# GpSimd's pooling operations taken in pairs behind VectorE's combinations

## The chip, the cores and the metric

The kernel runs on one core of one Trainium2 chip. The metric is device time in microseconds (us) of one execution, the median of several runs. TensorE's granted clock was 0.997 of full speed over the profiled execution.

## The reference: what is computed

One layer of a hybrid block over 1,024 latent tokens and 256 context tokens, width 1,024. Three branches read the normed, modulated input and are merged by gates; a SwiGLU feed-forward part follows. Two of the branches matter here.

```python
def diff_attention(q, k, v, lam, g_sub, lam_init):      # 4 heads, 8 blocks of 128 queries, 1,280 keys
    s = einsum('bqhsd,bkhsd->bhsqk', qblk, k) * scale    # two score maps, s = 0 and 1
    p = softmax(s)
    a = p[:, :, 0] - lam * p[:, :, 1]                    # the combination
    return einsum('bhqk,bkhe->bqhe', a, v)

def multiscale_pool(u, w_pool, pool_scale):              # 4 groups of 128 channels, windows 2, 4, 8, 16
    pooled = window_sum(u) / count - u                   # centred mean over the window
    return einsum('bngc,gcd->bngd', pooled, w_pool) * pool_scale
```

## The kernel before

The program is one block in which each engine has its own queue of instructions, written out by hand; order between engines comes from semaphores alone. The stages are: input products, differential attention with the pooling beside it (function `diff`), windowed attention (`window`), the merge, the output projection, the feed-forward part. All DMAs are issued from SyncE's queue, in the order in which they are written.

**Differential attention.** 4 heads of 8 tiles make 32 tiles. TensorE works in steps: in step i it computes the two score maps of tile i, turns tile i-2 of the combined map (10 transposes, L1246), and multiplies tile i-3 with the values (L1252, 10 products, 20 records in the trace). VectorE does in step i the two maxima of tile i from PSUM (L1353), then the combination of tile i-1 (L1368: `a = e1 * c1 + e0`, 128x1280, both inputs in SBUF), then two small operations. Each combination raises `a_ready`, which starts at 2, so `a_ready` reaches t+3 with the combination of tile t. TensorE's turn of tile t waits for `a_ready` t+3. ScalarE does the exponentials and copies out of PSUM.

**The heads' buffers.** Queries, keys, swapped keys and values of a head lie in one of two sets of buffers. Seven DMAs load a head (`load_head`, L1054 to L1057: 4 of 640 KB for keys, 2 of 512 KB for queries, each to 64 partitions, and 640 KB of values). The first score matmul of a head (step 8, 16, 24) waits until all seven have landed. Head 2 may be loaded when the products of tile 7 are done (`av_done` 8), head 3 when those of tile 15 are (`av_done` 16).

**The pooling.** GpSimd goes through four groups. For each it waits for its `u` and its counts (two DMAs, `u_in`), does 1, 2, 3 or 4 sums (L1196), a product with the reciprocal counts (L1199), a subtraction of `u` (L1200), raises `u_used`, and writes the high part (L1202, a cast) and the low part (L1203). That is 26 operations of about 1,024 columns, each waiting for the one before. Then it does 16 "pieces" of another sum (L1212 to L1215: a product, two halvings, a last sum), and each raises `piece_used`. Three pieces are in the buffers at a time. Before piece 6 it clears semaphores of the stages behind it. The window stage begins only when `piece_used` is 7, and ScalarE's and VectorE's second copy there waits for `piece_used` 16.

**SyncE's queue** has in this order (L1140 to L1183): head 1; constants; group 0 and pieces 0 to 2; for each further group g a wait for `u_used` g and its two loads; a wait for `av_done` 8 and head 2; two transfers into `stage`; pieces 3 to 5, each behind a wait for `piece_used` 1 to 3; a wait for `av_done` 16 and head 3; pieces 6 to 11, the last behind `piece_used` 9; a wait for `av_done` 24 and the keys and queries of the window stage; pieces 12 to 15.

Of the kernel before, what the change touches and what calls it, by code (L numbers as in the profile page):

```python
# [1080 lines left out]
def diff(nc, sem, block, banks, io, keep):  # L1081
# [7 lines left out]
    with ExitStack() as ctx:  # L1089
# [28 lines left out]
        a_ready, av_done, o_ready, sq_done, dve = sem("da_a"), sem("da_av"), sem("da_o"), sem("da_sq"), sem("da_dve")  # L1118
# [66 lines left out]
        @block.gpsimd  # L1185
        def _(pool):
            pool.wait_ge(*products_end)
            ch = Chain(pool, pool_step)
            ch.did(pool.memset(upad[:, 0:PAD], 0.0))
            ch.link(pool.memset(upad[:, PAD + SEQ:], 0.0))  # L1190
            for g, w in enumerate(POOL_WINDOWS):
                pool.wait_ge(u_in, 32 * (g + 1))
                src, width, step, i = upad, WW, 1, 0
                while step < w:
                    dst = win[i]
                    ch.link(pool.tensor_tensor(dst[:, 0:width - step], src[:, 0:width - step], src[:, step:width], ALU.add))  # L1196
                    src, width, step, i = dst, width - step, 2 * step, 1 - i
                other = win[i]
                ch.link(pool.tensor_tensor(other[:, 0:SEQ], src[:, PAD - w // 2:PAD - w // 2 + SEQ], inv[:], ALU.mult))  # L1199
                ch.link(pool.tensor_tensor(other[:, 0:SEQ], other[:, 0:SEQ], upad[:, PAD:PAD + SEQ], ALU.subtract))  # L1200
                pool.sem_inc(u_used, 1)
                ch.link(pool.tensor_copy(pooled_hi[:, g, :], other[:, 0:SEQ]))  # L1202
                ch.link(pool.tensor_tensor(pooled_lo[:, g, :], other[:, 0:SEQ], pooled_hi[:, g, :].bitcast(F32), ALU.subtract))  # L1203
            silu_x = keep["silu_x"]
            pool.wait_ge(*keep["last_gate"])
            for n in range(PIECES):
                out, piece = keep["late_rows"][:, n * P:(n + 1) * P], late_w[n % RING_P]
                pool.wait_ge(piece_in[n % RING_P], 16 * (n // RING_P + 1))
                if n == 6:
                    pool.wait_ge(av_done, 2 * TL)  # L1210
                    nc.clear_and_free_semaphores(keep["past"])
                ch.link(pool.tensor_tensor(piece[:], piece[:], silu_x[:].unsqueeze(2).to_broadcast([P, KC, P]), ALU.mult))  # L1212
                for k in (4, 2):
                    ch.link(pool.tensor_tensor(piece[:, 0:k, :], piece[:, 0:k, :], piece[:, k:2 * k, :], ALU.add))
                pool.tensor_tensor(out, piece[:, 0, :], piece[:, 1, :], ALU.add).then_inc(piece_used, 1)  # L1215

        @block.tensor
        def _(pe):
# [36 lines left out]
            def step(i):  # L1255
                t = i - LAG_TURN
                if i < TILES:
                    scores(i, 0)
                if 0 <= t < TILES:
                    pe.wait_ge(a_ready, t + 3)  # L1260
                    turn(t, i, "low")
                if i < TILES:
                    scores(i, 1)
                if 0 <= t < TILES:
                    turn(t, i, "high")
                    bank = turn(t, i, "last")
                elif t >= TILES:
                    _, bank = use(i, "last")
                if t >= 1:
                    for what in RING:  # L1270
                        b, used = slot(i - 1, what)
                        pe.wait_ge(free[b], used + 2)
                    products(t - 1, bank).then_inc(av_done, 1)
# [2012 lines left out]
```

## Time and profile before

| | us |
|---|---|
| median of 3 runs | 1798.11 (1797.95 to 1799.56) |
| the profiled execution's own time | 1797.41 |
| its span, first to last instruction | 1795.6 |
| differential attention, first score to the window stage's first | about 535 to 725 |

The profile names a line of the kernel for each instruction. A row of a timeline gives the start and the duration in microseconds, then the engine, the line, the operation and its tiles; in brackets stands how long the engine sat idle before it, and what ended that. SPq is SyncE's queue of DMA issues. For a DMA, the time to landing counts from the start of its issue.

### The profile page before, as it was taken

The page shows a single profiled execution, that of the slowest core. Times are in us where ns is not written, and L with a number is a line of the kernel's source. Part 1 is how long each engine was busy: PE and PEld are TensorE (multiplying, and loading weights), DVE is VectorE, ACT ScalarE, POOL GpSimd, SP SyncE. Part 2 cuts the span into 40 slices and gives each one's busy share as a digit, 9 for nine tenths or more (in the row PEclk, how much of TensorE's full clock was granted, in tenths as well). Part 3 has the DMA queues.
Part 4 walks back from the last instruction along what each step waited for, and adds up shares of the span by engine and source line. Part 5 has one row for each costly group of instructions (what it writes and reads, how often), then busy time and mean ns, then how long its engine had stood idle before and what let it go on. Part 6 is the DMA issues. An engine that isn't in the chain of part 4 may idle for free. (4 is left out here: it accounts for less than half of the span.)

```text
span 1795.6 us, 25730 instructions
## 1 busy us (share of the span) xinstructions
PE 1742.4 (97%) x9180; PEld 1482.6 (83%) x9180; DVE 1228.7 (68%) x1719; ACT 805.7 (45%) x1580; POOL 755.7 (42%) x464
## 2 busy tenths in 40 slices
PE   8999999999998999999999999999999999999998
PEld 6997888888877899888888878778888888888886
DVE  3528688879948999677743366876556556476767
ACT  3435343434637788655530045733333333344453
POOL 0307678776534877520022241455555555400000
PEclk9999999999999999999999999999999999999999
DMA  8333233435777566412024332223323323386734
GB/s 312 118 101 125 111 117 153 162 132 188 258 194 181 137 164 180 115 32 71 1 103 154 131 141 95 94 94 105 117 93 105 130 103 106 126 273 203 257 107 176
DMA packets 98376, 249.86 MB, mean 139 GB/s; under 512 B 12258, under 2 KB 25954, under 8 KB 98147
## 3 DMA queue, kind: packets, MB, share of 16 engines
q1 hardware_dynamic: 98274, 248.52, 41.6%
q8 instruction: 63, 1.03, 0.2%
q14 instruction: 39, 0.31, 0.1%
HBM read 183.07 MB, written 65.41 MB: 138 GB/s over the span
## 5 line engine op out<-in xcount | busy, mean ns | idle before, releaser
L729 POOL TENSOR_TENSOR ring<-raw_w,ring 128x512 fp32r<-128x512 f32 x120 | 187.0, 1576 | 138.7 <-ACT ring L600 138.6
L78 PE MATMUL psum<-h_hi,ring 128*128 128x512 f32 x400 | 156.5, 391 | 2.6 <-ACT z L646 2.0
L79 PE MATMUL psum<-h_lo,ring 128*128 128x512 f32 x400 | 156.3, 391 | 0.0
L80 PE MATMUL psum<-h_hi,ring 128*128 128x512 f32 x400 | 156.1, 390 | 0.0
L78 PE MATMUL psum<-u_slot 128*128 128x512 f32 x308 | 120.4, 391 | 1.0 <-DVE u_slot L2898 0.9
L80 PE MATMUL psum<-u_slot 128*128 128x512 f32 x308 | 120.1, 390 | 0.0
L79 PE MATMUL psum<-u_slot 128*128 128x512 f32 x308 | 119.9, 389 | 0.0
L600 ACT ACTIVATE ring<-raw_w 128x512 fp32r<-128x512 f32 x120 | 72.6, 625 | 100.0 <-DVE raw_w L889 32.8
L1353 DVE TENSOR_REDUCE mx<-psum 128x1 f32<-128x1280 f32 x64 | 95.1, 1487 | 7.0 <-PE psum L1239 6.2
L1286 ACT ACTIVATE e<-psum,neg_m 128x1280 f32<-128x1280 f32 x64 | 85.0, 1329 | 31.6 <-DVE neg_m L1354 31.6
L2497 POOL TENSOR_TENSOR cut_lo<-i_raw,cut_hi 128x512 fp32r<-128x512 f32 x44 | 66.9, 1520 | 59.2 <-ACT cut_hi L2352 59.2
L78 PEld LDWEIGHTS psum<-h_hi,ring 128*128 128x128 f32 x400 | 75.4, 188 | 19.1 <-issue 3.4
L80 PEld LDWEIGHTS psum<-h_hi,ring 128*128 128x128 f32 x400 | 75.5, 189 | 15.8
L79 PEld LDWEIGHTS psum<-h_lo,ring 128*128 128x128 f32 x400 | 75.5, 189 | 15.6
L2497 POOL TENSOR_TENSOR cut_lo<-stage,cut_hi 128x512 fp32r<-128x512 f32 x40 | 59.9, 1499 | 63.9 <-ACT cut_hi L2352 63.9
L1238 PE MATMUL psum<-k_st,q_st 128*128 128x512 f32 (+1 forms) x192 | 74.2, 387 | 5.9 <-ACT e L1286 4.8
L1685 ACT ACTIVATE we<-psum,wneg_m 128x640 f32<-128x640 f32 (+1 forms) x64 | 49.2, 768 | 62.5 <-DVE wneg_m L1799 59.8
L1252 PE MATMUL psum<-val,at 128*128 128x128 f32 x640 | 76.7, 275 | 0.0
L1252 PEld LDWEIGHTS psum<-val,at 128*128 128x128 f32 x640 | 74.0, 192 | 0.0
L78 PE MATMUL psum<-b_hi,cut_hi 128*128 128x512 f32 x176 | 69.6, 396 | 4.4 <-ACT gate_row L2394 2.1
L78 PE MATMUL psum<-m_parts,i_hi 128*128 128x512 f32 x176 | 69.5, 395 | 1.1 <-issue 0.7
L78 PE MATMUL psum<-i_t_hi,cut_hi 128*128 128x512 f32 x176 | 68.5, 389 | 1.3 <-POOL i_lo L2497 1.3
(409 smaller groups left out, 5222.2 us busy)
## 6 DMA issues: line engine op xcount, KB each, us to landing
raw_w<-in_w_pairs SPq DMA_DIRECT2D x40, 512.0 KB, 4.6
qk_dram<-room SPq DMA_DIRECT2D x26, 512.0 KB, 3.6
room<-in_w_ada SPq DMA_DIRECT2D x24, 512.0 KB, 5.3
gates_dram<-ost SPq DMA_DIRECT2D x24, 512.0 KB, 3.0
b_g<-gates_dram SPq DMA_DIRECT2D x8, 1536.0 KB, 7.5
stage<-in_w_ff SPq DMA_DIRECT2D x22, 512.0 KB, 5.9
i_raw<-in_w_ff SPq DMA_DIRECT2D x22, 512.0 KB, 4.8
f_dram<-h SPq DMA_DIRECT2D x22, 512.0 KB, 3.3
```

The costliest lines, as they stand in the source:

```text
L78: pe.matmul(out, sh, mh, start=first, stop=False, skip_group_check=onto)
L79: pe.matmul(out, sh, ml, start=False, stop=False, skip_group_check=onto)
L80: return pe.matmul(out, sl, mh, start=False, stop=last, skip_group_check=onto)
L600: act.activation(w_hi[i], source(p, i), ACT.Copy).then_inc(w_hi_ready, 1)
L729: pool.tensor_tensor(w_lo[i], source(p, i), w_hi[i].bitcast(F32), ALU.subtract).then_inc(w_lo_ready, 1)
L1238: pe.matmul(out, q, k_st[j][:, s, c0:c0 + w], start=True, stop=False)
L1252: mm = pe.matmul(bank[:, 2 * P:3 * P], at[t % 2][:, k, :], val[t // TL % 2][:, k, :], start=(k == 0), stop=(k == TT - 1))
L1286: act.activation(e[i % 2][s][:], psum[:, 3 * s * HALF:3 * s * HALF + TOK], ACT.Exp, scale=SCALE, bias=neg_m[:, i % 2, s:s + 1], accum_out= ...
L1353: ch.link(v.tensor_reduce(mx[:, s:s + 1], psum[:, 3 * s * HALF:3 * s * HALF + TOK], AX.X, ALU.max))
L1685: act.activation(e[u % 2][s][:, 0:keys], psum[:, 2 * s * HALF + CTX:2 * s * HALF + CTX + keys], ACT.Exp, scale=SCALE, bias=neg_m[:, u % 2, ...
L2497: pool.tensor_tensor(f_lo[i], source(q, i), f_hi[i].bitcast(F32), ALU.subtract).then_inc(fw_lo_ready, 1)
```

## The change

Each pooling operation on GpSimd gets a number from 0 to 25 over all four groups (a group's first is 0, 5, 11, 18). Ahead of each even one GpSimd waits for one more combination: ahead of number n for `a_ready` 6 + n/2, which is the combination of tile 3 + n/2. So numbers 0 and 1 may run once tile 3 is combined, 14 and 15 once tile 10 is, 24 and 25 once tile 15 is. No operation is added or taken away, and SyncE's queue stays as it is.

```diff
             ch.link(pool.memset(upad[:, PAD + SEQ:], 0.0))
+            ops = 0
+
+            def behind_combine():
+                nonlocal ops
+                if ops % 2 == 0:
+                    pool.wait_ge(a_ready, 6 + ops // 2)
+                ops += 1
+
             for g, w in enumerate(POOL_WINDOWS):
                 pool.wait_ge(u_in, 32 * (g + 1))
                 src, width, step, i = upad, WW, 1, 0
                 while step < w:
                     dst = win[i]
+                    behind_combine()
                     ch.link(pool.tensor_tensor(dst[:, 0:width - step], ...))
                     src, width, step, i = dst, width - step, 2 * step, 1 - i
                 other = win[i]
+                behind_combine()
                 ch.link(pool.tensor_tensor(other[:, 0:SEQ], ..., inv[:], ALU.mult))
+                behind_combine()
                 ch.link(pool.tensor_tensor(other[:, 0:SEQ], other[:, 0:SEQ], upad[:, PAD:PAD + SEQ], ALU.subtract))
                 pool.sem_inc(u_used, 1)
+                behind_combine()
                 ch.link(pool.tensor_copy(pooled_hi[:, g, :], other[:, 0:SEQ]))
+                behind_combine()
                 ch.link(pool.tensor_tensor(pooled_lo[:, g, :], ...))
```

## Rows read from the trace of the kernel before

**Rows 1.** The page's first part: busy time and share of each engine.
```profile
PE 1742.4 (97%) x9180; PEld 1482.6 (83%) x9180; DVE 1228.7 (68%) x1719; ACT 805.7 (45%) x1580; POOL 755.7 (42%) x464
```

**Rows 2.** Windows: length, busy time by engine, clock, DMA share, GB/s; the pooling's stretch.
```profile
564.00:632.00 68.00, 62.37 (x455) 57.30 (x453) 64.18 (x78) 51.55 (x112) 60.90 (x27) 1.00 0.52 136
```

**Rows 3.** Timeline of VectorE: combinations of tiles 4, 10, 15 and 16.
```profile
568.66 3.23 DVE L1368 SCALAR_TENSOR_TENSOR a<-e,c 128x1280 f32<-128x1280 f32 x1
...
606.41 3.12 DVE L1368 SCALAR_TENSOR_TENSOR a<-e,c 128x1280 f32<-128x1280 f32 x1
...
638.57 2.09 DVE L1368 SCALAR_TENSOR_TENSOR a<-e,c 128x1280 f32<-128x1280 f32 x1
...
644.27 2.09 DVE L1368 SCALAR_TENSOR_TENSOR a<-e,c 128x1280 f32<-128x1280 f32 x1
```

**Rows 4.** Lines of VectorE: all 32 combinations, min, median and max in ns.
```profile
L1368 DVE SCALAR_TENSOR_TENSOR a<-e,c x32: 1541/2090/3658, 545.1 to 726.7; 128x1280 f32<-128x1280 f32 x32
```

**Rows 5.** Timeline of GpSimd: pooling.
```profile
566.07 2.00 POOL L1199 TENSOR_TENSOR win<-win,inv 128x1024 f32<-128x1024 f32 x1
568.15 2.39 POOL L1200 TENSOR_TENSOR win<-win,upad 128x1024 f32<-128x1024 f32 x1
...
586.65 1.04 POOL L1202 CAST y_hi<-win 128x1024 fp32r<-128x1024 f32 x1 [0.17 <-POOL win L1200]
...
601.00 3.52 POOL L1200 TENSOR_TENSOR win<-win,upad 128x1024 f32<-128x1024 f32 x1
...
629.27 2.38 POOL L1203 TENSOR_TENSOR y_lo<-win,y_hi 128x1024 fp32r<-128x1024 f32 x1
```

**Rows 6.** Timeline of GpSimd: firsts of pieces 0, 3, 6, 12, 15, and the end.
```profile
631.73 1.90 POOL L1212 TENSOR_TENSOR late_w<-late_w,silu_x 128x1024 f32<-128x1024 f32 x1
...
648.81 1.90 POOL L1212 TENSOR_TENSOR late_w<-late_w,silu_x 128x1024 f32<-128x1024 f32 x1
...
677.11 1.90 POOL L1212 TENSOR_TENSOR late_w<-late_w,silu_x 128x1024 f32<-128x1024 f32 x1 [11.18 <-issue]
...
717.36 1.90 POOL L1212 TENSOR_TENSOR late_w<-late_w,silu_x 128x1024 f32<-128x1024 f32 x1 [6.03 <-DMA late_w<-in_w_ada]
...
734.41 1.90 POOL L1212 TENSOR_TENSOR late_w<-late_w,silu_x 128x1024 f32<-128x1024 f32 x1
...
738.55 0.46 POOL L1215 TENSOR_TENSOR late_rows<-late_w 128x128 f32<-128x128 f32 x1
```

**Rows 7.** Timeline of TensorE: first score of steps 4, 5, 16, 24, window.
```profile
557.97 0.48 PE L1238 MATMUL psum<-k_st,q_st 128*128 128x512 f32 x1
...
563.62 0.48 PE L1238 MATMUL psum<-k_st,q_st 128*128 128x512 f32 x1
...
632.81 0.48 PE L1238 MATMUL psum<-k_st,q_st 128*128 128x512 f32 x1
...
679.30 0.48 PE L1238 MATMUL psum<-k_st,q_st 128*128 128x512 f32 x1
...
725.12 0.36 PE L1570 MATMUL psum<-k_st,q_st 128*128 128x256 f32 x1
```

**Rows 8.** Timeline of SyncE's queue: head 2's last issue, head 3's first and last.
```profile
609.49 0.64 SPq L1057 DMA_DIRECT2D val<-vals_dram  x1
...
651.16 0.58 SPq L1054 DMA_DIRECT2D q_st<-qk_dram  x1
...
655.05 0.60 SPq L1057 DMA_DIRECT2D val<-vals_dram  x1
```

**Rows 9.** Tile view of head 2's value load, issued at 609.49.
```profile
DMA to landing us min/median/max: 21.9/21.9/21.9
```

**Rows 10.** Tile view of head 3's value load, issued at 655.05.
```profile
DMA to landing us min/median/max: 19.7/19.7/19.7
```

**Rows 11.** Windows, columns as above: while head 2 loads.
```profile
615.00:620.00 5.00, 5.00 (x40) 4.76 (x40) 4.61 (x6) 4.12 (x9) 4.84 (x3) 1.00 1.03 211
```

**Rows 12.** Timeline of ScalarE: the copy that waits for the last piece.
```profile
746.42 0.59 ACT L1697 ACTIVATE wpt<-psum 128x512 f32<-128x512 f32 x1
```

## The prediction

> **What bounds the kernel now.** I read the page's first part, then windows over differential attention, then the timelines of the engines and of SyncE's queue there. TensorE is busy for 97% of the span [rows 1], so a stage costs what TensorE waits in it. While the pooling runs, TensorE is busy 62.4 of 68 us and VectorE 64.2 [rows 2]: here VectorE holds TensorE up. The reason is the combination, whose 32 durations go from 1.54 to 3.66 us [rows 4]. The one of tile 4 began at 568.66, while GpSimd's subtraction was under way until 570.54, and took 3.23; the cast behind it came only at 570.72 [rows 3, 5]. So the two engines take turns at something, and the later one waits for the earlier one's instruction to end.
>
> TensorE's own pace is 5.65 us a step (557.97 to 563.62) [rows 7]. From tile 4 to tile 15 the combinations came 69.91 us apart over 11 steps, 6.36 each [rows 3]. A combination of 2.09 still lets the steps come at 5.70 (638.57 to 644.27) [rows 3], so a delay of half a microsecond is nearly free. Everything above is 11 x (6.36 - 5.65) = 7.8 us, the most that a better place for the pooling could give.
>
> **The change, step by step.** *The pairs fit.* Between the end of one combination and the start of the next lie 5.65 - 1.54 = 4.11 us. A product takes 2.00, a subtraction 2.37 to 2.39 when nothing stops it, a cast 1.04, a low part 2.38 [rows 5]; a sum, of nearly the same width, I take at the product's 2.00. With 0.1 between them pairs last 3.5 to 4.5 us. The longest reach some 0.4 us into the next combination, which a step hides. So the combinations of tiles 4 to 14 should come every 5.65 us with 1.5 to 2.1 us each.
>
> *But a pair a step fixes when a buffer is given back.* SyncE's queue holds head 2 behind group 3's `u`, and that behind `u_used` 3, which comes after operation 15, the second of the pair behind tile 10's combination. That combination starts at 568.66 + 6 x 5.65 = 602.56 and ends at 604.10; 0.1 for the wait, 2.00 and 2.37 with 0.1 between give 608.7, and I add 0.1 for what the longer pairs push: 608.8. Before, that subtraction ended at 601.00 + 3.52 = 604.52 [rows 5]. Everything behind it in the queue is 4.3 us later; 3.9 if no pair pushes, 5.3 if each of the long ones does.
>
> *Head 2.* Before, its values were issued at 609.49 and landed 21.9 later, at 631.39 [rows 8, 9], 26.87 after the subtraction. TensorE wanted them at 632.81 [rows 7]: 1.42 us to spare. Now they land at 608.8 + 26.87 = 635.7, and a stage that has gained 7 us wants them at about 626. TensorE stands for nine microseconds, and the first score of step 16 comes 635.7 - 632.81 = 2.9 later than before. The whole gain has gone into this wait, whatever the pairs do to the combinations.
>
> How fast can the load be? In its middle the DMA engines are busy throughout (1.03) and move 211 GB/s [rows 11], and 4,224 KB at that rate are 20.5 us, about what is seen. The Trainium skill, SBUF — State Buffer, section "Summary: rules for kernel authors", estimates transfers between HBM and SBUF at about 358 GB/s; an estimate from that page is 12 us for the head, with which it would land before 626 and nothing would stall. The row differs: six of the seven transfers go to 64 partitions, for which the same page's section "Door 1: The DMA port swizzle" gives half the ports and at most about 218 GB/s. I take the row.
>
> *The pooling's end.* Operations 24 and 25 wait for the combination of tile 15, which stands in VectorE's queue behind the maxima of tile 16, so behind head 2. It starts 5.0 us after the step's first score (563.62 to 568.66) [rows 3, 7], at 640.7, and ends at 642.2. A cast and a low part with 0.1 around each take it to 645.8; before, the pooling ended at 629.27 + 2.38 = 631.65 [rows 5]. GpSimd is 14.2 us late.
>
> *Head 3.* Its loads stand behind pieces 3 to 5, that is behind `piece_used` 3. Three pieces took 648.81 - 631.73 = 17.1 us [rows 6]; the last one, beside no combination, took 739.01 - 734.41 = 4.6 [rows 6], so three take between 13.8 and 17.1. The first piece will start 0.4 ahead of a combination, so they will meet as before; I take 17.1. Then `piece_used` 3 comes at 663.0 and the first issue at 663.4, against 651.16 before; values are issued 3.9 behind the first (651.16 to 655.05) and land 19.7 later [rows 8, 10]: 663.4 + 3.9 + 19.7 = 687.0. Without a stall the stage would want them at 635.7 + (679.30 - 632.81) = 682.2. So TensorE stands again, 4.8 us, and the first score of step 24 is 687.0 - 679.30 = 7.7 later than before.
>
> *Behind it.* With TensorE 7.7 late, GpSimd should not be late again. Its first six pieces and the clearing take what they took, 677.11 - 631.73 = 45.4 [rows 6], so piece 6 starts at 691.2, 14 late. Head 3 shifted the window stage's keys by about 12; before, even piece 12, issued behind them, had landed by 717.36 [rows 6], 7.8 ahead of the window stage's first score at 725.12 [rows 7], which is now at 732.8 and wants them no sooner. The last piece ended at 739.01 and ScalarE's copy that waits for it ran at 746.42 [rows 6, 12]: 7.4 to spare. Piece 12 is then at 729.4, and four pieces at 4.6 to 5.4 end by 751 at the latest, against a copy wanted at 754.1. Cover remains, 3 us of it.
>
> *Sum.* 1797.41 + 2.9 + 4.8 = 1805.1 against the profiled execution's own time; the median of the runs lies 0.7 above that, so 1805.8. What TensorE has lost by step 24 it doesn't get back later, since it is busy throughout.
>
> **The rivals.** *A, one stall only.* If pieces 0 to 2 don't meet combinations (13.8 instead of 17.1) and head 3 lands 1.5 us sooner, it comes as it is wanted, and only head 2's 2.9 remains: 1801.0. For it: head 3 took 2.2 less than head 2 to land. Against it: all of pieces 0 to 5 met combinations before.
>
> *B, faster.* The heads are in time and the steps keep 5.65: 7.8 less, 0.7 given back where the unpaced pieces first meet a combination, gives 1797.4 - 7.1 + 0.7 = 1791. For it speaks only that the 7.8 is really there. It decides where head 2 lands within 626 - 608.8 = 17 us of the subtraction, against 26.87 seen; nothing moves between before and after in that load but its start. The skill's general transfer rate, named above, is the one reason to think so.
>
> *C, more behind.* The clearing, the window stage's keys or the last piece use up the 3 us of cover: 2 to 4 us on top, 1809.
>
> *D, the change doesn't do what it says.* A group's `u` lands after its pair's turn, operations fall out of step, the combinations still meet them. Then tile 10's comes near its old 606.41, `u_used` 3 is at 612 or later, and both heads slip with it: 1809 to 1810. Against it: a pair of other work lies between a group's subtraction and the next one's first sum.
>
> **The numbers.** Forecast 0.62, A 0.14, B 0.06, C 0.10, D 0.08. The forecast alone has 3.9 to 5.3 for the subtraction and 13.8 to 17.1 for the pieces: 1802 to 1807.5. The range takes in part of A, and C and D: 1800.5 to 1809.5. What a measurement tells from no change is 0.2%, 3.6 us, so up to 1801.7 is the same: B is faster (0.06), most of A and the forecast's lower edge are the same (0.13), the rest is slower (0.81).
>
> **What would show it.** Right: combinations of tiles 4 to 14 at 1.5 to 2.1 us; group 2's subtraction ending near 608.8; TensorE idle some nine microseconds ahead of its first score of step 16, released by the head's DMA; the pooling's end near 646; a second idle of about five ahead of step 24. Wrong: no idle ahead of step 16 (B), none ahead of step 24 (A), a window stage that starts by more than 8 us later (C), combinations of 3 us among the pairs (D). What would overturn it is a head load that lands much sooner after its issue than in the trace before.

## The result, and the profile after

The changed kernel takes **1813.14 us** (median of 4 runs, 1811.99 to 1814.67) against 1798.03 for the kernel before on the same chip: ratio 1.0078, 95% interval 1.0066 to 1.0090, so it is slower by 0.8%. Run a second time, beside two of the experiments, it took 1811.91 (1811.14 to 1813.21) against 1798.96: 1.0075, interval 1.0061 to 1.0088. The prediction was 1805.8 with a range of 1800.5 to 1809.5. The direction was right, the size was not: half of the loss is missing from the sum. The profiled execution took 1814.67 with a span of 1812.9, which is 17.3 more than the span before. The marks below show where 13.9 of these arise; the others arise later and are taken up behind the account of the prediction. Lines behind the change are 13 higher than before: the combination, L1368, is now L1381, and the score, L1238, is L1251.

First VectorE's combinations. The timeline of VectorE after the change shows those of tiles 4, 10, 15 and 16:

```profile
568.43 1.54 DVE L1381 SCALAR_TENSOR_TENSOR a<-e,c 128x1280 f32<-128x1280 f32 x1
...
602.35 1.54 DVE L1381 SCALAR_TENSOR_TENSOR a<-e,c 128x1280 f32<-128x1280 f32 x1
...
642.91 1.54 DVE L1381 SCALAR_TENSOR_TENSOR a<-e,c 128x1280 f32<-128x1280 f32 x1
648.81 2.54 DVE L1381 SCALAR_TENSOR_TENSOR a<-e,c 128x1280 f32<-128x1280 f32 x1
```

The two of 3.23 and 3.12 [rows 3] are now 1.54. All eleven of tiles 4 to 14 lie between 1.54 and 2.20, and they come 5.67 apart ((625.10 - 568.43) / 10). But tile 15's is 4 us later than before (642.91 against 638.57), though tile 10's was 4 us earlier. Between them lies a wait. The view of TensorE's waits over 560 to 740 (what it waited for, total, times, longest) names it, and the timeline of TensorE shows the first scores of steps 16, 17, 24 and 25 and of the window stage, and of the second head there:

```profile
PE psum L1251 <- DMA val<-vals_dram: 14.9, 2, 9.5
```

```profile
635.79 0.79 PE L1251 MATMUL psum<-k_st,q_st 128*128 128x512 f32 x1 [9.47 <-DMA val<-vals_dram]
636.39 0.63 PE L1252 MATMUL psum<-k_sw,q_st 128*128 128x512 f32 x1
...
644.12 0.47 PE L1251 MATMUL psum<-k_st,q_st 128*128 128x512 f32 x1
644.43 0.39 PE L1252 MATMUL psum<-k_sw,q_st 128*128 128x512 f32 x1
...
690.02 0.80 PE L1251 MATMUL psum<-k_st,q_st 128*128 128x512 f32 x1 [5.43 <-DMA val<-vals_dram]
...
698.53 0.47 PE L1251 MATMUL psum<-k_st,q_st 128*128 128x512 f32 x1
...
739.04 0.36 PE L1583 MATMUL psum<-k_st,q_st 128*128 128x256 f32 x1
...
751.40 0.36 PE L1583 MATMUL psum<-k_st,k_sw 128*128 128x256 f32 x1
```

Read first the bracket at 635.79: TensorE stood 9.47 us for head 2's values and began step 16 at 635.79, 2.98 later than before [rows 7]. Then read the durations behind it: a score of 512 columns takes 0.63 at 636.39 and 0.39 at 644.43, by the same instruction. Step 16 lasts 8.33 (to 644.12), where TensorE's own pace is 5.65. The same again behind the second wait: 5.43, then 8.51 from 690.02 to 698.53. Windows of the changed kernel say why (columns as in [rows 2]; the clock is the third number from the end, 1.00 being 2.4 GHz):

```profile
564.00:632.00 68.00, 62.15 (x461) 57.87 (x459) 57.47 (x79) 53.92 (x117) 48.10 (x24) 0.99 0.44 110
626.00:636.00 10.00, 0.53 (x4) 0.34 (x4) 1.18 (x3) 1.95 (x7) 4.68 (x2) 0.76 1.07 248
636.00:640.00 4.00, 4.00 (x13) 3.42 (x14) 1.56 (x2) 0.60 (x1) 0.00 (x0) 0.50 0.17 69
640.00:644.00 4.00, 4.00 (x30) 3.81 (x29) 2.73 (x4) 2.38 (x3) 0.00 (x0) 0.81 0.02 6
690.00:694.00 4.00, 3.98 (x12) 3.43 (x13) 1.37 (x1) 0.59 (x1) 1.66 (x1) 0.50 0.51 203
694.00:698.00 4.00, 4.00 (x26) 3.78 (x25) 2.69 (x5) 2.17 (x4) 3.77 (x5) 0.73 0.04 8
748.00:752.00 4.00, 4.00 (x26) 4.00 (x25) 0.00 (x0) 0.26 (x1) 3.84 (x4) 0.65 0.01 2
```

While TensorE stands, the granted clock falls (0.76 over 626 to 636), and from 636 to 640, the first work behind the wait, it is 0.50, which is 1.2 GHz: TensorE is busy for 4.00 of 4 us there, with scores that take 0.63 instead of 0.39. The row of 690 to 694 repeats it behind the second wait. The last row, 748 to 752, has the low clock with no long wait ahead of it; it is taken up below.

The feeders: the last operations of GpSimd's pooling (the wait ahead of the cast is the one for tile 15's combination), and SyncE's queue with head 2's last issue and head 3's first and last.

```profile
606.50 2.36 POOL L1211 TENSOR_TENSOR win<-win,upad 128x1024 f32<-128x1024 f32 x1
...
644.52 1.04 POOL L1214 CAST y_hi<-win 128x1024 fp32r<-128x1024 f32 x1 [12.82 <-DVE a L1381]
645.64 2.38 POOL L1216 TENSOR_TENSOR y_lo<-win,y_hi 128x1024 fp32r<-128x1024 f32 x1
```

```profile
614.00 0.63 SPq L1057 DMA_DIRECT2D val<-vals_dram  x1
...
665.63 0.59 SPq L1054 DMA_DIRECT2D q_st<-qk_dram  x1
...
669.83 0.66 SPq L1057 DMA_DIRECT2D val<-vals_dram  x1
```

Group 2's subtraction ends at 608.86, against 604.52 before [rows 5]; head 2's last issue is 4.5 later [rows 8] and its values take 21.8 to land, as before [rows 9]. The pooling ends at 648.02, 16.4 later than before [rows 5], head 3's first issue is 14.5 later [rows 8], and its values take 20.1 to land (19.7 before [rows 10]).

### The profile page after: what moved, and what is told of

Read it like the earlier page. It is cut to its first block and busy times, and to the rows that moved or that the text cites. A ratio compares the mean times of both kernels' runs of the same rounds, so it can differ in the third digit from the quotient of the medians.

```text
span 1812.9 us, 25739 instructions
## 1 busy us (share of the span) xinstructions
PE 1749.3 (96%) x9180; PEld 1488.6 (82%) x9180; DVE 1221.6 (67%) x1719; ACT 805.9 (44%) x1580; POOL 746.0 (41%) x464
## 5 line engine op out<-in xcount | busy, mean ns | idle before, releaser
L1251 PE MATMUL psum<-k_st,q_st 128*128 128x512 f32 (+1 forms) x192 | 76.8, 400 | 20.4 <-DMA val<-vals_dram 14.9
L78 PEld LDWEIGHTS psum<-u_slot 128*128 128x128 f32 x308 | 57.8, 188 | 14.6 <-DVE u_slot L2916 1.6
```

The source lines that it names most:

```text
L78: pe.matmul(out, sh, mh, start=first, stop=False, skip_group_check=onto)
L1251: pe.matmul(out, q, k_st[j][:, s, c0:c0 + w], start=True, stop=False)
```

## The experiments

The kernels ran in three groups, each group on one chip with its own runs of the kernel before (medians 1798.33, 1798.95 and 1798.96). The theory formed from the profile above: two waits for heads, each of them late by what the prediction said, and behind each wait a step at the low clock, which the sum left out and which also delays GpSimd and so head 3. The rivals: the extra loss comes from the pairs themselves (the two engines' last operations, the 13 waits); or a first step behind a late head is slow for another reason.

**The waits filled with work.** TensorE is given matmuls of no use, 36 ahead of the wait for head 2 and 20 ahead of that for head 3. They read the old head's buffers and write a bank that the next score overwrites.

```diff
                 if t == 0 and s == 0:
+                    if h >= 2:
+                        pe.wait_ge(exp_done[s], i + 1)
+                        for _ in range({2: 36, 3: 20}[h]):
+                            pe.matmul(banks[0], q_st[1 - j][:, s, 0:P], k_st[1 - j][:, s, 0:HALF], start=True, stop=True)
                     pe.wait_ge(head_in[j], 16 * HEAD_DMAS * (h // 2 + 1))
```

> The changed kernel, with matmuls on old operands put ahead of TensorE's two waits for a head (36 ahead of step 16, 20 ahead of step 24), so that TensorE works while it waits; what they write is overwritten by the scores. Theory (the waits for heads 2 and 3 cost their length and also a slow clock behind each): the granted clock stays at full speed at step 16, whose first score stays at 635.8; the combination of tile 15 starts at about 640.7 instead of 642.9, the first score of step 24 comes 2 us sooner (688), the window stage's first score 2 to 3 us sooner again: about 1808 us (1806.5 to 1809.5). Rival (the clock behind a wait costs nothing, because loads and GpSimd set the time): 1812 or more.

It took 1809.93 (1807.75 to 1811.46), ratio 1.0061, interval 1.0048 to 1.0074. The expected 3 us less were there, but the interval overlaps the changed kernel's, so it ran again with the changed kernel on the same chip.

> The changed kernel itself once more, so that the next two stand beside it on one chip: 1812 to 1815 by both theories. Theory (the step behind each wait runs at a low granted clock): idle times of 9 and 5 us ahead of steps 16 and 24, and 8.0 to 8.6 us from those steps' first scores to the next ones'. The drop of the clock at the window stage's start, which two of ten profiles of other kernels show as well, may be there or not.

> The changed kernel with matmuls of no use in its two waits, 36 and 20, beside the changed kernel of the same call. Theory (slow clock behind the wait costs 2.1 to 2.9 us at each of the two steps, less what the later start of the filling leaves): 3 to 6 us less than the changed kernel, and 5.7 us for steps 16 and 24. Rival (the steps behind a wait are slow for another reason, such as the pairs' last operations or the DMA queue): within 1.5 us of the changed kernel.

The changed kernel: 1811.91 (1811.14 to 1813.21). With its waits filled: **1808.31** (1805.75 to 1809.12), ratio 1.0051, interval 1.0037 to 1.0065: 3.6 us less, and no run of the one reaches a run of the other. The steps of the changed kernel behind its waits were 7.49 and 7.95, a little under the 8.0 to 8.6 that I expected. The filled kernel's timeline of TensorE has the first scores of steps 16, 17, 24, 25 and of the window stage, and its windows the clock behind the waits:

```profile
634.95 0.50 PE L1255 MATMUL psum<-k_st,q_st 128*128 128x512 f32 x1 [1.05 <-DMA val<-vals_dram]
...
640.61 0.47 PE L1255 MATMUL psum<-k_st,q_st 128*128 128x512 f32 x1
...
686.77 0.50 PE L1255 MATMUL psum<-k_st,q_st 128*128 128x512 f32 x1 [0.88 <-DMA val<-vals_dram]
...
692.45 0.48 PE L1255 MATMUL psum<-k_st,q_st 128*128 128x512 f32 x1
...
732.30 0.37 PE L1587 MATMUL psum<-k_st,q_st 128*128 128x256 f32 x1
```

```profile
636.00:640.00 4.00, 4.00 (x33) 3.83 (x32) 3.45 (x5) 2.24 (x4) 0.00 (x0) 1.00 0.08 29
640.00:644.00 4.00, 4.00 (x29) 3.65 (x28) 3.50 (x6) 3.27 (x9) 2.65 (x2) 1.00 0.00 0
688.00:692.00 4.00, 4.00 (x34) 3.82 (x33) 3.62 (x5) 2.41 (x4) 2.84 (x2) 1.00 0.37 143
```

Head 2 lands no sooner (634.95 against 634.71 in the second profile of the changed kernel), and the pairs and GpSimd's waits are all there; what differs at step 16 is the clock. Head 3 lands 1.6 sooner (686.77 against 688.35), since tile 15's combination, behind which GpSimd's last pair waits, starts 1.5 sooner (639.66 against 641.19). Steps 16 and 24 take 5.66 and 5.68, the clock stays at 1.00 in them, and the window stage begins at 732.30 where the changed kernel began it at 739.04, and at 737.37 in its second profile. That is the low clock's price shown, and it speaks against both rivals.

**A late head without any pair.** In the kernel before, SyncE holds head 2 back behind the combination of tile 11; then the same with 25 matmuls in the wait.

```diff
             sp.wait_ge(av_done, TL)
+            sp.wait_ge(a_ready, 14)
             load_head(io, sp, 2, heads[0], head_in[0])
```

> The kernel before, without any pair on GpSimd; one wait is added on SyncE's queue, so that head 2 is issued only behind the combination of tile 11. Theory (each wait of TensorE costs its own length and then some 2 us more, because the granted clock falls to 0.50 behind it): that combination ended at 614.67, so the head's first issue is near 614.8 instead of 605.4, its values land between 638.6 and 640.8, TensorE stands 6 to 8 us ahead of step 16, whose first score comes 5.8 to 8 us later than before; the step from there takes near 8 us instead of 5.7, and head 3 is not late. Time: 5.8 to 8 plus 2 to 2.7 behind the wait, 1806 to 1809. Rival (the slow step behind the wait in the changed kernel came from GpSimd's pairs and its late operations): step 16 keeps 5.7 us, 1804 to 1806, and no granted clock under 0.9 behind the wait.

> The kernel before with head 2 held back behind the combination of tile 11, and 25 matmuls of no use in the wait of 6.7 us that this makes, without any pair. Theory: the first score of step 16 stays where it was without the filling, near 637.4, the step takes 5.7 us instead of 7.65, the granted clock stays at 1.00, and the time is 1.5 to 2.5 us less than without the filling, 1801.5 to 1803.5. Rival (a first step behind a late head is slow by itself): the step keeps 7.65 us, 1804 to 1806.

Unfilled it took 1804.32 (1802.81 to 1807.02), ratio 1.0036, interval 1.0023 to 1.0049; the values landed 19.3 behind their issue, at 637.42, somewhat sooner than the 638.6 to 640.8 expected. By its time alone it lies in the rival's band and below the theory's. The profile decides (first scores of steps 16 and 17, and two windows behind the wait):

```profile
637.42 0.80 PE L1239 MATMUL psum<-k_st,q_st 128*128 128x512 f32 x1 [6.71 <-DMA val<-vals_dram]
...
645.07 0.47 PE L1239 MATMUL psum<-k_st,q_st 128*128 128x512 f32 x1
```

```profile
636.00:640.00 4.00, 2.58 (x8) 2.21 (x9) 0.00 (x0) 0.00 (x0) 3.77 (x5) 0.50 0.93 363
640.00:644.00 4.00, 4.00 (x26) 3.73 (x25) 3.15 (x4) 2.02 (x3) 3.77 (x4) 0.79 0.44 142
```

The step takes 7.65, at 0.50 and then 0.79, with no pair in the kernel. Filled, the same rows are:

```profile
640.53 0.50 PE L1243 MATMUL psum<-k_st,q_st 128*128 128x512 f32 x1 [1.40 <-DMA val<-vals_dram]
...
646.23 0.48 PE L1243 MATMUL psum<-k_st,q_st 128*128 128x512 f32 x1
```

```profile
636.00:640.00 4.00, 3.12 (x14) 2.25 (x12) 0.00 (x0) 0.00 (x0) 3.77 (x5) 1.00 1.14 286
640.00:644.00 4.00, 3.47 (x22) 3.10 (x23) 1.88 (x3) 0.80 (x2) 3.84 (x4) 1.00 0.88 327
```

The step is 5.70 at full clock, as expected. The time is not less: 1804.72 (1802.56 to 1806.81), interval 1.0021 to 1.0045, where 1801.5 to 1803.5 was expected. This execution entered the whole stage 2.1 us later (combination of tile 0 at 547.25 against 545.15), so step 16 began 3.1 later; counted from that combination its window stage began 2.24 sooner (183.78 against 186.02). Behind that, this profile loses 1.6 again between 772 and 1060, with a clock of 0.67 over 784 to 788 where the unfilled one has 1.00. So the step confirms the theory; the expected gain in time was not seen, and with such differences between executions, and the two kernels on different chips, their times decide nothing.

**Which wait costs what.** Two kernels keep only one of the thirteen waits of `behind_combine`: the one ahead of operation 24 (behind tile 15's combination) or the one ahead of operation 14 (behind tile 10's, the pair that gives `u_used` 3).

```diff
-                if ops % 2 == 0:
+                if ops == 24:        # in the other kernel: ops == 14
                     pool.wait_ge(a_ready, 6 + ops // 2)
```

> Of the thirteen waits only the last is kept, ahead of operation 24, for the combination of tile 15. Theory: no wait ahead of step 16; the pooling ends about 12.7 us later than in the kernel before, so head 3 is issued near 662 and lands near 685.5, where 679.3 is wanted; a wait of 6 and 2 to 3 us of slow clock: about 1807 us (1804 to 1809). Rival (it is the pacing of all the operations, or the pooling's late end at the window stage, that costs): within 2 us of the kernel before, 1798, since a single wait paces nothing.

> Of the thirteen waits only the one ahead of operation 14 is kept (behind the combination of tile 10); the operations ahead of it and behind it run as they can. Theory: the operations up to 13 meet combinations as in the kernel before, so tile 10's combination comes near its old 606, group 2's subtraction ends near 612, head 2 lands near 639, TensorE stands 6 to 7 us ahead of step 16, and a slow step of 8 us stands behind that; the operations behind 15 meet the combinations of tiles 11 to 15 less than before, or as much; the pooling ends near 640, head 3 is 8 late and lands near 682 against 687 wanted. Time 1804 to 1808. Rival (the waits for the last pair, ahead of operation 24, and for the middle one are both needed for the loss): under 1801.

With operation 24's wait alone: 1807.23 (1806.45 to 1810.33), ratio 1.0051, interval 1.0038 to 1.0065. Head 2 is in time, but GpSimd stands 12.17 us for tile 15's combination, head 3's first issue slips to 661.17, and TensorE stands 6.07 ahead of step 24, which starts at 686.19 and takes 7.55. With operation 14's wait alone: 1805.70 (1804.84 to 1810.00), ratio 1.0043, interval 1.0030 to 1.0056. GpSimd stands 9.66 for tile 10's combination, TensorE 8.63 ahead of step 16 (640.45; I had expected 6 to 7), that step takes 8.42, and head 3 is in time. Each half of the loss can be had without the other; both came out in the expected band. Twelve of the thirteen waits are not needed for either.

**Each pair one combination earlier.** All thirteen waits stay; each asks for the combination before.

```diff
-                    pool.wait_ge(a_ready, 6 + ops // 2)
+                    pool.wait_ge(a_ready, 5 + ops // 2)
```

> The changed kernel with each pair one combination earlier (the waits count from 5 instead of 6). Theory (only the time at which u_used 3 comes decides): the combination that releases operations 14 and 15 is that of tile 9 near 597, group 2's subtraction ends near 603.2 instead of 608.9, head 2 lands near 630, TensorE stands some 4 us and starts step 16 about 2.5 us earlier than in the kernel before, with a slow step of some 8 us behind it; the last pair stands behind the combination of tile 14, ahead of the wait, so the pooling ends near 630 and head 3 is in time. Time 1796 to 1800. Rival (the loss of the changed kernel lies in the pairs themselves, in their 26 waits, and not in when the buffer comes free): 1808 to 1813.

1800.54 (1794.82 to 1804.61, 12 runs), ratio 1.0006, interval 0.9996 to 1.0016: no difference from the kernel before, and 12 us off the changed kernel, with all thirteen waits in place. The time is just outside the band (1796 to 1800), and the path to it was partly wrong. Group 2's subtraction ended at 606.10 instead of 603.2: group 0's `u` and counts came only at 563.6, the first pairs' turns had passed by then, and the operations ran unpaced into the combinations of tiles 4 and 6 (3.21 and 3.11). So step 16 began at 633.75 behind a wait of 4.54, with a step of 7.66 behind it; no wait was left ahead of step 24.

**The heads in time.** A second buffer for `u` and counts, made of the places of two of the pieces, lets group 3's load go ahead without `u_used` 3, so that head 2 stands behind `u_used` 2 only; the pieces from 1 on then come behind the pooling. In a second version pieces 3 and 4 get places in the freed `u` buffers, so that head 3 stands behind `piece_used` 1 instead of 3. The core of the edits:

```diff
-                if g:
-                    sp.wait_ge(u_used, g)
-                sp.dma_start(upad[:, PAD:PAD + SEQ], io["u"][g]).then_inc(u_in, 16)
+                if g >= 2:
+                    sp.wait_ge(u_used, g - 1)
+                sp.dma_start(upads[g % 2][:, PAD:PAD + SEQ], io["u"][g]).then_inc(u_ins[g % 2], 16)
...
-                if n >= RING_P:
-                    sp.wait_ge(piece_used, n - RING_P + 1)
+                if n >= 5:
+                    sp.wait_ge(piece_used, n - 4 if n < 8 else n - 2)
```

> The changed kernel with a second buffer for a group's u and counts, laid over the buffers of pieces 1 and 2, which are loaded behind the last subtraction instead. So group 3's u waits for u_used 2, and head 2 is issued when the products of tile 7 are done. Theory: head 2 lands near 625, the combinations of tiles 4 to 14 keep 5.65 us a step, and there is no wait ahead of step 16 (626); head 3 still waits for three pieces and lands near 677 where 673 is wanted, a wait of about 4 and up to 3 us of slow clock: 1795 to 1800 us. Rival (pairs cost time in themselves, or the load of head 2 is not set by its place in SyncE's queue): the wait ahead of step 16 stays, 1808 or more.

> As two_u, and pieces 3 and 4 go into the u buffers once the pooling has left them, so that head 3 stands behind piece_used 1 alone. Theory: head 3 is issued when the products of tile 15 are done (about 645) and lands near 669 where 673 is wanted: no wait for a head, no slow clock, and the pairs' gain shows: 1791 us (1789 to 1795), the upper end if the last pieces or the window stage's keys come late by 1 to 4 us. Rival (pairs have no gain to give): 1797 or more.

The first took 1802.67 (1799.11 to 1806.16, 12 runs), ratio 1.0022, interval 1.0014 to 1.0031, more than the 1795 to 1800 expected: there was no wait at step 16, but 5.76 at step 24, which began at 680.24 where 677 was expected, and a step of 8.10 behind it. The second took **1793.35** (1791.32 to 1797.63, 10 runs), ratio 0.9974, interval 0.9965 to 0.9983, as expected: faster than both kernels, with no wait for a head. A control has the buffers and the order of the second, with GpSimd unpaced as in the kernel before.

> Control for the version that was faster: the same second buffer for u and counts and the same order of pieces and heads, but GpSimd's pooling operations run without waits, as in the kernel before. Theory (the pairs give their gain by keeping the combinations of tiles 4 to 14 at 1.5 to 2.2 us; the buffers only keep the heads from being late): combinations of 3 us among tiles 4 to 14 again, those tiles 6.3 us apart, no wait of TensorE for a head, 1797 to 1800, which is the kernel before within what can be told. Rival (the buffers and the order gave the gain, the pairs nothing): 1792 to 1795.

1797.43 (1794.01 to 1798.75, 11 runs), ratio 0.9991, interval 0.9982 to 0.9999: about the kernel before, as the theory has it. VectorE's lines over 567 to 632 in the control, and over 570 to 632 with the pairs, group eleven combinations each (busy, mean ns):

```profile
L1375 DVE SCALAR_TENSOR_TENSOR a<-e,c 128x1280 f32<-128x1280 f32 x11 | 25.4, 2311 | 0.0
```

```profile
L1388 DVE SCALAR_TENSOR_TENSOR a<-e,c 128x1280 f32<-128x1280 f32 x11 | 18.2, 1655 | 0.0
```

So the pairs save VectorE 7.2 us over eleven combinations, and tiles 4 to 14 come 56.7 apart instead of 61.1 (571.23 to 627.89 against 567.96 to 629.05). Of these 4.4 the ratios to the kernel before show 3.1 (0.9991 against 0.9974, of 1798). That is less sure than the rows: the two ran on different chips, their intervals meet at 0.998, and from tile 0's combination to the window stage's first score the two profiles differ by only 2.3 (175.08 against 177.40). The gain against the kernel before is 0.26%, just above what can be told.

## Why the prediction was wrong

**What held.** The pairs fit: combinations of 1.54 to 2.20, 5.67 apart (predicted 1.5 to 2.1, 5.65). The Trainium skill, SBUF — State Buffer, section "SBUF: two separate sides", has VectorE's instructions with two SBUF inputs and GpSimd's share one pair of ports that one of them holds for a whole instruction. The rows above agree: a combination takes 2.31 on average in the control, where GpSimd is unpaced, and 1.66 with the pairs. The subtraction ended at 608.86 (608.8), head 2's values landed at 635.79 (635.7), and the first wait was 9.47 (about nine). Three pieces took 17.1 again (648.10 to 665.19). Rival A fell with the second wait, B with the first; D did not happen in the changed kernel, though the experiment with the earlier pairs shows its mechanism. C's sign came, a window stage more than 8 us later (13.92), but not by C's mechanism: piece 12 started at 731.28, the last piece ended at 752.93, and the ScalarE copy behind it ran at 761.93, so GpSimd's cover held.

**What failed** is the step "It starts 5.0 us after the step's first score, at 640.7", and with it the sum: its two terms, 2.9 and 4.8, are what the two late heads cost by their landing alone, and what is lost behind a wait stands in it at nothing. Both took the work behind a wait at the full pace that rows 3 and 7 show of a TensorE that never stood. In its place: behind each wait TensorE works at half clock at first (0.50 in the windows above), and the step there takes 7.5 to 8.5 instead of 5.7. So tile 15's combination came 7.12 behind step 16's first score, step 24 began 10.7 later than before instead of 7.7, and the window stage 13.9 later. The chain, in the changed kernel and in the one whose waits were filled:

| stretch, us | before | predicted | after | waits filled (second run) |
|---|---|---|---|---|
| step 16's first score, against before | 0 | +2.9 | +2.98 | +2.14 |
| from there to tile 15's combination | 5.76 | 5.0 | 7.12 | 4.71 |
| step 16's first score to step 24's | 46.49 | 51.3 | 54.23 | 51.82 |
| step 24's first score to the window stage's | 45.82 | 45.8 | 49.02 | 45.53 |
| window stage's first score, against before | 0 | +7.7 | +13.92 | +7.18 |

The last column is the prediction's own chain, met within a microsecond once the clock is kept up. (That kernel's median is still 9.35 above its kernel before, not 7.7: from the first to the second window score its profile has 13.23 where the kernel before has 10.76, for the reason left open below.) The difference between the predicted column and the one after is the missing term, and it enters twice. Between steps 16 and 24 it is 2.9: the combination 2.1 later pushes the pooling's end from 645.8 to 648.02, head 3's first issue from 663.4 to 665.63, and its load took 0.8 longer than assumed. Behind step 24 it is 3.2: 8.51 for that step, where the kernel before took 5.66, is 2.85 of it. Together they are 6.2 of the 9.6 by which the profiled execution missed its own sum (1814.67 against 1805.1); the median missed by 7.3.

Over waits of 4.5 to 9.7 us the price shows no relation to the wait's own length:

| kernel | wait ahead, us | step behind it, us |
|---|---|---|
| earlier pairs, step 16 | 4.54 | 7.66 |
| changed, step 24 (two profiles) | 5.43, 5.50 | 8.51, 7.95 |
| second `u` buffer, step 24 | 5.76 | 8.10 |
| operation 24 alone, step 24 | 6.07 | 7.55 |
| no pairs, head 2 held back, step 16 | 6.71 | 7.65 |
| operation 14 alone, step 16 | 8.63 | 8.42 |
| changed, step 16 (two profiles) | 9.47, 9.68 | 8.33, 7.49 |
| filled, steps 16 and 24 (second run), step 16 without pairs | 1.05, 0.88, 1.40 | 5.66, 5.68, 5.70 |

The Trainium skill, TensorE: Matmul & The Clock Gate, section "HAM oscillation — how this bites in real kernels", tells of the same thing: a wait for a DMA between bursts of matmuls drops the clock, and the next burst starts at the low one. The trace agrees (0.50 in the rows above), and it is the rule that the prediction should have weighed: it had forecast waits of nine and of five microseconds.

**What stays open.** What makes the clock fall elsewhere. In the changed kernel's first profile it fell a third time, at the window stage, where no long wait stands ahead. The group of values' products there, in the first and in the second profile of the same kernel, and the second profile's window:

```profile
747.86 3.79 PE L1265 MATMUL psum<-val,at 128*128 128x128 f32 x20
```

```profile
745.98 2.40 PE L1265 MATMUL psum<-val,at 128*128 128x128 f32 x20
```

```profile
748.00:752.00 4.00, 4.00 (x38) 4.00 (x37) 2.01 (x5) 2.64 (x9) 3.14 (x5) 1.00 0.02 6
```

The same instructions, with the same short gaps around them, cost 1.4 more in one execution than in the other. Both profiles of the filled kernel and that of the control have such a drop at this place too; the kernel before and the fastest kernel don't. It does not need the pairs, since the control has none. And the first profile has a fourth drop, at the feed-forward part's first products, where its windows read

```profile
1172.00:1176.00 4.00, 4.00 (x11) 3.13 (x10) 3.97 (x6) 1.26 (x2) 0.58 (x1) 0.50 0.17 68
```

The kernel before has a lesser one near there (0.69 over 1148 to 1152). With these two the 17.3 are complete: 13.9 up to the window stage, 1.6 in it (12.36 from its first score to the second head's, against 10.76), 1.75 around the fourth drop, and 0.1 between. The second profile has full clock at the window stage but 0.57 over 1072 to 1076, and loses 2.0 between 748 and 1086. So such drops differ from execution to execution. The microsecond by which the median's miss of 7.3 exceeds 6.2 is of their size, but that it comes from them is not shown. What sets them off was not found, nor how often the timed runs have them.

## What to carry to other kernels

A stall of TensorE can cost its length and then the slow work behind it: here 1.8 to 2.9 us a time, behind stalls of 4.5 to 9.7 us. So price every wait that a forecast creates as two terms, and follow the second to the engines that TensorE feeds, since their lateness can set the next stall. Pacing an engine to keep it out of another's way also delays whatever its last operation gives back: before adding the waits, follow each buffer and each semaphore that the paced engine releases to the queue behind it, and make room there first (here a second buffer for `u` and counts, with the pieces moved behind it, turned a loss of 0.8% into a gain of 0.3%; the second buffer alone left a loss of 0.2%).

## What the runs showed of the hardware that was not expected

- A score of 512 columns takes 0.63 at the low clock and 0.39 to 0.40 at the full one, and the step of which the scores are a part 7.5 to 8.5 us behind a wait against 5.7 at the full clock.
- Matmuls of no use in a wait kept the clock at 1.00 though TensorE still stood 0.63 to 1.40 us behind them, and won back 3.6 us of the changed kernel's time.
- A stage that no edit touches is entered at times up to 3 us apart: the combination of tile 0 began between 544.55 and 547.67 in the profiles, and at 545.15 and 547.25 in two kernels that are alike up to there. A difference of 2 us between two profiles has to be counted from a mark just ahead of the edit.
